# Triangular inverse and block compression: one more product per level instead of transposes, and hidden products with full-width weights

**Trace summary.** How to read it: one execution, slowest core, us unless ns; L and a number is a source line. 1 busy time by engine, 2 the same in 40 slices (tenths; PEclk the granted TensorE clock), 3 DMA queues, 4 the chain that set the end, 5 groups by cost and what they waited for, 6 DMA issues and landing times.

```text
span 937.8 us, 13178 instructions
## 1 busy us (share of the span) xinstructions
PE 896.4 (96%) x5474; PEld 783.2 (84%) x5474; DVE 557.0 (59%) x794; ACT 430.7 (46%) x577; POOL 61.6 (7%) x72
## 2 busy tenths in 40 slices
PE   5999999999999999999699999999989899999996
PEld 5998999899998888887599998787877788888885
DVE  4855564564657566555469789654366556666442
ACT  6644444743345444444365524753433444444341
POOL 1000000000030000000100163100000000000000
PEclk9999999999999999999999999999999999999999
DMA  9557744455455445556467645004564466655441
GB/s 301 176 197 209 229 141 136 145 166 177 135 180 180 156 160 180 166 197 215 138 207 148 163 102 179 1 1 136 140 218 138 155 194 189 191 184 184 157 157 45
DMA packets 127489, 151.75 MB, mean 162 GB/s; under 512 B 16919, under 2 KB 93078, under 8 KB 127430
## 3 DMA queue, kind: packets, MB, share of 16 engines
q1 hardware_dynamic: 127290, 150.83, 51.7%
q0 software_dynamic: 64, 0.07, 0.0%
q10 hardware_dynamic: 76, 0.02, 0.0%
HBM read 148.80 MB, written 3.68 MB: 163 GB/s over the span
## 4 chain that ended last, share of the span: by engine, by line
PE 87%; DVE 8%; ACT 2%; issue 1%; POOL 0%; DMA 0%; ACTq 0%; POOLq 0%; DVEq 0%
PE bank L486 25%; PE bank L487 24%; PE bank L488 24%; DVE w_lo L1779 2%; DVE arena L2118 1%; PE bank L551 1%; PE bank L920 1%; PE bank L938 1%; ACT w_hi L1301 1%; PE bank L632 1%; PE bank L612 1%; PE bank L731 1%; PE bank L969 1%; PE bank L950 1%; PE bank L1140 1%
## 5 line engine op out<-in xcount | busy, mean ns | idle before, releaser
L1779 DVE TENSOR_TENSOR w_lo<-ring,w_hi 128x2048 fp32r<-128x2048 f32 (+2 forms) x133 | 301.3, 2270 | 197.4 <-ACT w_hi L1301 197.2
L1301 ACT ACTIVATE w_hi<-ring 128x2048 fp32r<-128x2048 f32 (+2 forms) x133 | 250.0, 1881 | 142.4 <-PE bank L488 128.7
L486 PE MATMUL bank<-h_hi,w_hi 128*128 128x256 f32 (+1 forms) x640 | 184.8, 289 | 4.3 <-DVE w_lo L1779 3.0
L488 PE MATMUL bank<-h_hi,w_lo 128*128 128x256 f32 (+1 forms) x640 | 181.7, 284 | 0.0
L487 PE MATMUL bank<-h_lo,w_hi 128*128 128x256 f32 (+1 forms) x640 | 181.7, 284 | 0.0
L486 PE MATMUL bank<-w_hi,h_hi 128*128 128x512 f32 (+1 forms) x400 | 155.7, 389 | 0.7 <-DVE h_lo L1816 0.7
L488 PE MATMUL bank<-w_hi,h_lo 128*128 128x512 f32 (+1 forms) x400 | 152.7, 382 | 0.0
L487 PE MATMUL bank<-w_lo,h_hi 128*128 128x512 f32 (+1 forms) x400 | 152.4, 381 | 0.0
L486 PEld LDWEIGHTS bank<-h_hi,w_hi 128*128 128x128 f32 (+1 forms) x640 | 122.9, 192 | 7.3 <-DVE w_lo L1779 3.4
L487 PEld LDWEIGHTS bank<-h_lo,w_hi 128*128 128x128 f32 (+1 forms) x640 | 123.0, 192 | 0.7 <-issue 0.5
L488 PEld LDWEIGHTS bank<-h_hi,w_lo 128*128 128x128 f32 (+1 forms) x640 | 122.9, 192 | 0.0
(11 more groups left out here) (315 smaller groups left out, 1242.2 us busy)
## 6 DMA issues: line engine op xcount, KB each, us to landing
ring<-in_w_in SPq DMA_DIRECT2D x60, 1024.0 KB, 5.2
ring<-in_w_gate_up SPq DMA_DIRECT2D x44, 512.0 KB, 4.6
ring<-in_w_down SPq DMA_DIRECT2D x10, 1024.0 KB, 5.1
ring<-in_w_mem_kv SPq DMA_DIRECT2D x8, 1024.0 KB, 6.6
ring<-in_w_gla_out SPq DMA_DIRECT2D x4, 1024.0 KB, 5.0
ring<-in_w_x_out SPq DMA_DIRECT2D x4, 1024.0 KB, 5.0
ring<-in_w_dsa_out SPq DMA_DIRECT2D x4, 1024.0 KB, 5.3
ring<-in_w_o SPq DMA_DIRECT2D x4, 1024.0 KB, 5.1
```

The costliest lines, as they stand in the source:

```text
L486: mm(o, ah, bh, start=start, stop=False, skip_group_check=True)
L488: return mm(o, al, bh, start=False, stop=stop, skip_group_check=True)
L1301: act(w_hi[:, k % NHI, 0:m], ring[:, order.index(name) % NSLOT, 0:m], ACT.Copy)\
L1779: tt_(w_lo[:, i, 0:m], ring[:, i, 0:m], w_hi[:, k % NHI, 0:m].bitcast(F), ALU.subtract)\
```

**Old kernel.**

- median of 3 runs: 939.63 us (938.28 to 939.73)
- profiled execution: 939.73 us
- its span: 937.8 us
- TensorE matmul busy: 896.4 us, 96%
- VectorE busy: 557.0 us, 59%
- ScalarE busy: 430.7 us, 46%
- granted TensorE clock: 0.989 of full speed
- chain that ended last, by engine: PE 87%, DVE 8%, ACT 2%

**Computes.**

```python
def gated_delta_rule_chunked(q, k, v, beta, g):
    ...
    a_low = jnp.where(strict, jnp.einsum('bhnid,bhnjd->bhnij', kb, k) * decay, 0.0)
    ia = a_low + jnp.eye(c, dtype=q.dtype)
    u = lax.linalg.triangular_solve(ia, v * beta[..., None], left_side=True, lower=True, unit_diagonal=True)
    w = lax.linalg.triangular_solve(ia, kb * jnp.exp(gc)[..., None], left_side=True, lower=True, unit_diagonal=True)
    ...

def compress_blocks(kv, pos_emb, w1, w2):      # CMP_BLOCK 32, CMP_STRIDE 16, CMP_HIDDEN 128: 15 blocks
    ...
    blocks = kv[:, idx] + pos_emb[:, None, :]
    hid = jax.nn.silu(jnp.einsum('bnlgd,ldh->bgnh', blocks, w1))
    return jnp.einsum('bgnh,hd->bgnd', hid, w2)
```

**Change tried.** The hidden layer multiplies with the weights as the stationary side, 128 columns wide, and the block values as the moving side, repeated four times to 120 columns; keys and values accumulate in two parts of one bank, and the sum over quarters and the copy of its input are gone. The second product of the compression is issued right behind `level(1)`. In the levels the transposes of `TmT` and their ScalarE copies are gone; instead `level_end` of levels 1 to 4 has a further set of eight products (bank `xx`), which VectorE adds to `Tm`. On VectorE one pending weight split is asked for ahead of the first additions.

```diff
-            for j in range(0, 16, 2):
-                for q in range(4):
-                    kv, k = q // 2, j + q % 2
-                    ins = mm(bank[32 * q:32 * q + 32, 0:128], flat(cblk_at + 480 * kv + 30 * k, 32), w[kv][:, k, :],
-                             start=j == 0, stop=j == 14, tile_position=(0, 32 * q), skip_group_check=True)
+                for j in range(16):
+                    ins = mm(bank[:, 128 * kv:128 * kv + 120], w[kv][:, j, :],
+                             cblk[kv][:, j, :].unsqueeze(1).broadcast_to([128, 4, 30]), start=j == 0, stop=j == 15)
             done("hid", ins)
...
-            def hidden_sum():
-                pe.wait_ge(*read("hid"))
-                bank = open_bank("hs")
-                by_branch = ident.rearrange("p (a b) -> p a b", a=2)
-                mm(bank[:, 0:60], hid_rows, by_branch[:, :, 0:30], start=True, stop=False)
-                done("hs", mm(bank[:, 0:60], hid_rows, by_branch[:, :, 32:62], start=False, stop=True))
...
-                if n == 1:
-                    return
-                for t in range(TT):
-                    bank = open_bank(f"tm{n}{t}")
-                    for h in range(4):
-                        ins = nc.tensor.transpose(bank[:, 128 * h:128 * h + 128], TmT[:, 4 * t + h, :], ident)
-                    done(f"tm{n}{t}", ins)
...
             def level_end(n):
                 for t in range(TT):
                     pe.wait_ge(*read(f"lz{n}{t}"))
-                    if n > 1:
-                        pe.wait_ge(*read(f"tm{n}{t}"))
+                    if n < 5:
+                        bank = open_bank(f"xx{n}{t}")
+                        for h in range(4):
+                            ins = mm(bank[:, 128 * h:128 * h + 128], zst[:, 4 * t + h, :], Tm[:, 4 * t + h, :],
+                                     start=True, stop=True)
+                        done(f"xx{n}{t}", ins)
...
             level(1)
-            hidden_sum()
+            compressed_keys()
             nsa_logits(0)
             nsa_logits(1)
-            compressed_keys()
             level_end(1)
...
-                if n > 1:
-                    for t in range(TT):
-                        copy(f"tm{n}{t}", Tm[:, 4 * t:4 * t + 4, :].rearrange("p a b -> p (a b)"))
...
-            copy("hid", hid_rows, bank_of("hid")[:, 0:128])
+            hidden_tanh()
             level_copy(1)
-            hidden_tanh()
...
+            lows(splits_by["t01"] + 1)
             ib = ident.unsqueeze(1).broadcast_to([128, 8, 128])
...
-                ve.wait_ge(*full(f"t0{t}"))
+                bank_ready(f"t0{t}")
...
                     bank_ready(f"xt{n}{t}")
+                    if n < 5:
+                        tt_(Tm[:, s, :], Tm[:, s, :], by_head(f"xx{n}{t}"), ALU.add).then_inc(reader(f"xx{n}{t}"), 1)
                     tt_(TmT[:, s, :], TmT[:, s, :], by_head(f"xt{n}{t}"), ALU.add).then_inc(reader(f"xt{n}{t}"), 1)
```

More of the change, by code:

```diff
@@ L302, in build @@
         cblk = [flat(cblk_at + 480 * i, 480).rearrange("p (j n) -> p j n", j=16) for i in range(2)]
-        hid, hid_rows = flat(cblk_at + 968, 64), flat(cblk_at, 128)
+        hid = flat(cblk_at + 960, 64)
         norm_cols = flat(norm_at, 16)
@@ L997, in compressed_keys @@
             def compressed_keys():
-                pe.wait_ge(*read("hs"))
+                pe.wait_ge(*read("hid"))
                 pe.wait_ge(signal("w2_in"), 32)
@@ L1559, in hidden_tanh @@
             def hidden_tanh():
-                bank_ready("hs")
+                bank_ready("hid")
                 sc.wait_ge(signal("rope_cos"), 4)
-                hb = bank_of("hs")[:, 0:60].rearrange("p (a b) -> p a b", a=2)
+                hb = bank_of("hid")[:, 0:256].rearrange("p (a b) -> p a b", a=2)[:, :, 0:30]
                 act(pc[:, :, 0:30], hb, ACT.Tanh, scale=0.5).then_inc(signal("hid_tanh"), 1)
@@ L2208, in _ @@
             for t in range(TT):
-                ve.wait_ge(*full(f"t0{t}"))
+                bank_ready(f"t0{t}")
                 tt_(TmT[:, 4 * t:4 * t + 4, :], by_head(f"t0{t}"), ident.unsqueeze(1).broadcast_to([128, 4, 128]), ALU.add)\
                     .then_inc(reader(f"t0{t}"), 1)
-            bank_ready("hs")
+            bank_ready("hid")
             ve.wait_ge(signal("hid_tanh"), 1)
-            hb = bank_of("hs")[:, 0:60].rearrange("p (a b) -> p a b", a=2)
+            hb = bank_of("hid")[:, 0:256].rearrange("p (a b) -> p a b", a=2)[:, :, 0:30]
             stt(hid.rearrange("p (a b) -> p a b", a=2)[:, :, 0:30], pc[:, :, 0:30], 1.0, hb, ALU.add, ALU.mult)\
-                .then_inc(reader("hs"), 1)
+                .then_inc(reader("hid"), 1)
             pcv = pc.rearrange("p t (h n) -> p (t h) n", n=16)[:, :, 0:15]
```

**Forecast.** TensorE was taken to bound the kernel, so added work counts almost whole: 5.4 + 4.5 + 0.3 = 10.2 us, taken as 10.0 for filled idle pieces; 939.6 + 10.0 = 949.6 us, range 947.2 to 951.8.

**After the run.** Run time went up by 1.4%.

The kernel after takes 952.84 us (951.22 to 954.28, 4 runs), the kernel before 939.68 us in the same comparison (938.28 to 941.26, 4 runs). The ratio is 1.0141, 95% interval 1.0127 to 1.0154: 13.2 us slower, and 1.0 us above the top of the predicted range. The execution of the kernel after that was profiled is among its shortest: 951.25 us, just inside that range.

A forecast was written before the change was run, and what follows sets the result against it.

The forecast's parts named there:

- three terms: The sum's parts from hidden layer to levels' end: hidden layer 5.4 us, levels 4.5 us, waits 0.3 us more.
- Hidden layer: Compression's hidden layer: 64 full-width passes take 7.4 to 7.9 us instead of 1.88; net 5.1 to 5.7 us more.
- Products of the levels: Four levels: transposes removed save 3.5 us, extra float32 products add 8.0 us; net +4.5 us.
- Waits: TensorE's waits on VectorE: longer in level 2, 0.54 us before compressed transposes vanishes, those behind levels stay; net +0.3 us.
- The strongest way to the other side: Hidden layer and levels: wide passes overlap, extra products hide in waits; about 936.5 us; faster by over 0.2%: chance 0.02.

**Why the prediction was wrong.**

The direction was right. The time missed because the sum had no term for TensorE's clock: the waits behind the levels were taken to stay, and they grew. The rest of the sum, about 10 us, came out by luck, as its three terms were off by -0.6, -0.9 and +1.5 us.

- **Main cause, shown: TensorE has more to do on the path that sets the end.** This, 8.4 us of work and 1.8 us of longer waits beside it, is about 10 of the 13.2 us by which the kernel got slower (939.68 to 952.84 us). With the wide hidden layer alone the kernel took 945.2 us against 939.3 us, and the stretch from the hidden layer to the first use of the inverse grew by 4.8 us. With the new levels alone it took 944.95 us, and the stretch grew by 5.4 us. Together that is 10.1 of the 13.3 us by which the stretch of the kernel after grew (52.35 to 65.64 us). With 2.3 us of unused products ahead of the hidden layer, the kernel after was traced without a low clock in the stretch, which then took 62.49 us: 10.1 us more than before again.
- **Hidden layer, predicted 5.1 to 5.7 us net, measured 4.8.** The mechanism held: 64 passes with full-width weights took 7.14 us, 112 ns a pass, against 1.88 us, 29 ns a pass, in four column quarters. The pass was taken too large (116 to 124 ns), because the 16 passes from which it came were priced by their time in the chain, 1.98 us, and not from their first start to the start of what follows, which is 1.79 us in level 2 of the kernel before. The trace agrees with the Trainium skill, TensorEngine Tiling (Array Packing), section Key Properties: different tiles can load weights and multiply in parallel.
- **Products of the levels, predicted +4.5 us net, measured +3.6.** Eight further products took 1.8 us a level, not 2.0, for the same reason; the transposes that went were 0.87 us a level, as predicted.
- **Waits, predicted +0.3 us, measured +1.8 (4.2 to 6.0 us).** The step that failed: "the last addition of a level still comes after the last product, so the waits behind the levels stay". The additions to `Tm` were expected to run under the next products of the level. But not one addition comes after the last product, but two: the product into `xt` reads `Tm`, so the addition to `Tm` must wait for it, and it was issued ahead of the addition to `TmT`. Each of the waits behind levels 3 and 4 grew from 1.31 to 1.91 us. With the additions to `Tm` issued behind the awaited probabilities the waits were 1.31 us again and the kernel took 949.0 us in place of 952.84. This was in the diff, in the order of the lines. In level 2 the waits grew by a further 0.6 us net.
- **The clock, predicted nothing, measured 3 us.** Behind the two waits of 1.91 us the granted clock fell to the lower of its two levels (1.2 GHz of 2.4; the windows show 0.51 to 0.64), and a product that took 1.52 us took 2.83 and 2.16 us. Against the trace without these drops the stretch was 3.15 us longer. This is the term by which the time left the range of 947.2 to 951.8 us. The runs without a trace agree: taking from the time of each run the share of its span that the clock wasn't granted, as an estimate, leaves 928.6 us on average in 16 runs of the kernel before and 938.5 us in 20 of the kernel after, 9.9 us apart, while their average times, 939.3 and 952.9 us, are 13.6 us apart. The profiled run with both drops took 951.25 us, inside the range, as it had 1.6 us less of other losses than the traced run of the kernel before, which had a lower clock near its start.
- **That the idle TensorE costs the clock: borne out by the times, not by the traces.** With twelve unused transposes in each of the two waits, and nothing else changed, the kernel took 949.84 us (948.16 to 951.14, clocks 0.987 to 0.991), a ratio of 1.0109 in place of 1.0141, and no run was as long as the shortest of 20 without the fill (951.16 us, clocks 0.981 to 0.987). With the additions to `Tm` issued later it took 3.8 us less than the kernel after, where the waits in its trace are only 1.1 us shorter. The trace with the fill has no drop in the stretch, but neither has that of the kernel after with 2.3 us of products ahead, whose waits of 1.91 us were not filled.
- **What the clock hangs on besides the wait stays open.** With the new levels alone, waits of 1.91 us left the clock at 1.00 in the trace, and the four runs (944.53 to 946.21 us) show no extra 3 us. With 4.8 us of unused products ahead of those levels, the run that was profiled had no drop and took 947.8 us, while the other three took 952.4 to 953.9 us. With the wide hidden layer alone, where the traced waits are 1.31 us, one of six runs had a clock of 0.983 and took 947.8 us too. The Trainium skill, TensorE: Matmul & The Clock Gate, section Part 1, says that the activity monitor's window runs freely and isn't reset when a kernel starts; that would let the same wait fall well or badly. The runs agree with it, but don't prove it: only one run of each kernel has a trace.
- **The strongest way to the other side did not come.** It was a kernel some 3 us faster, with the wide products overlapping and the extra level products hidden in TensorE's waits. The wide products did not overlap their passes as the narrow ones did, and the further level products filled none of TensorE's waits behind levels 3 and 4. (Its own terms, 3.5 and 0.4 us off 939.6, make 935.7 us and not 936.5.)

**What to carry to other kernels.**

Here a product that replaces a transpose cost two passes for one in float32 (16 passes in 1.8 us against 8 in 0.87), and a pass with a narrow stationary operand in a column quarter 29 ns against 112 at full width: price both by start-to-start times, not by a group's busy time. Where a product reads a tile that is then updated in place, the update can't hide under that product; issue it behind whatever the bottleneck engine waits for next. A wait on the bottleneck engine that grows can cost more than its own length, as the clock may fall behind it: 1.2 us of longer waits came with about 3 us of lower clock here, and with twelve unused transposes in each of the two waits the kernel took 3 us less. One trace shows the clock of one run only; the granted clocks of all runs tell whether it is typical.

**What the runs showed of the hardware that was not expected.**

- The time of one kernel comes in steps with its granted clock. In 20 runs of the kernel after, a clock of 0.987 went with 951.2 to 951.6 us, 0.985 with 952.6 to 953.4 us, and 0.983 with 954.3 to 954.5 us (one run of 954.47 us has 0.981): about 1.5 us for each 0.002. The two drops in the trace cost some 3 us together, so a step is of the size of one drop more or less.
- A wait of 1.31 us never came with a lower clock behind levels 3 and 4 in the traces of this case (before, the wide hidden layer alone, the late additions). Waits of 1.91 us came with it in one trace of four.
- VectorE's operations on 128 x 2 elements usually take 0.16 us. One took 2.24 us in the kernel after, and it ended when GpSimd's operation on 128 x 1024 elements did:

```profile
587.16 2.24 DVE L1991 TENSOR_TENSOR arena<-arena 128x2 f32<-128x2 f32 x1
```

```profile
587.03 2.35 POOL L1722 TENSOR_TENSOR arena<-arena 128x1024 f32<-128x1024 f32 x1 [7.71 <-PE bank L911]
```

The kernel before has the same pair at the same place of the program (2.25 us, beside 2.35 us on GpSimd). The probabilities for which TensorE waits in level 2 (1.04 us before, 1.53 us after) come right behind it. That the one holds up the other, and that the wait would go without it, is read from the times; no run changed it.
